# A streaming encoder layer on 8 cores: cache staging, transposes and the sample's buffers rearranged at the two ends of the run

## The edit

- In Z, main tiles 2 and 3 (the third and fourth) transpose by DMA, and the last tile, 31, transposes on TensorE. P is as before (the condition for dmaT loses an upper bound that cut nothing off).
- stage_C loads the cached band keys into four parts of tg (the gate buffer of the sample's parity) in place of qkn, is recorded ahead of the sample's projection, and takes the window cache first. The cache's key and value slots are others.
- The sample's dense stage has its own buffers sA, sM and sT, placed in the W_in piece of columns 0 to 511, which nothing reads after the sample's q projection.
- The last tile's gate projections are recorded behind the sample's projection; tail_from lies one tile earlier; the copies of the cache to the outputs wait on tile 30's residual buffer and not on tile 31's. TAIL_BOOST is 0.0 and so moves nothing.

```diff
@@ build @@
+    def slb(kt):
+        if kt >= SB:
+            return [NT - 5, NT - 4, NT - 3, NT - 2, NT - 6][kt - SB] % RB_
+        return kt % RB_
+
+    def sla(kt):
+        if kt >= SB:
+            return (NT - 3 if kt == SB + 3 else NT - 2) % RA_
+        return kt % RA_
...
-        t["dmaT"] = t["kind"] == "main" and 4 <= t["n"] < NT
+        t["dmaT"] = t["kind"] == "main" and t["n"] >= 4
+        t["dmaZ"] = t["kind"] == "main" and t["n"] >= 2
...
-                if t["dmaT"]:
+                if t["dmaZ"] and t["n"] < NT - 1:
                     dmaT(actT[:, hf * 512:(hf + 1) * 512], src[:, hf * 512:(hf + 1) * 512], sres[hf],
                          ["actT_a" if hf == 0 else "actT_b"])
                     continue
...
@@ stage_Zs @@
-        lo, hi = ["actT_a"], ["actT_b"]
-        pairm = t1[:, 512:640]
+        ri = WPIECES.index((0, 512))
+        dead = W_in[ri].rearrange("p c n -> p (c n)")
+        sA, sM, sT = dead[:, 0:1024], dead[:, 1024:2048], dead[:, 2048:3328].bitcast(F32)
+        WR = [f"W_in_r{ri}"]
...
+        lo, hi = ["sA_a"], ["sA_b"]
+        pairm = sT[:, 512:640]
...
-        bank, bres = sdense(W_ow, "W_ow", lambda k_: actT[:, k_ * 128:k_ * 128 + 64], ra, 4)
-        gate(0, bank, bres, t1[:, 0:512], ["t1_0"])
+        bank, bres = sdense(W_ow, "W_ow", lambda k_: sA[:, k_ * 128:k_ * 128 + 64], ra, 4)
+        gate(0, bank, bres, sT[:, 0:512], ["sT_0"])
...
@@ stage_C @@
+        cst = tg[samp["li"] % 2]
+        sl = sla(SB + 3)
+        S.ins("pool", "dma_start", out=qkn[:, 1024:1152], in_=ckw[:, :], w=["qkn_ka"], dma=("ccKw", 1))
         for i in range(4):
-            sl = (SB + i) % RB_
-            off, rres = regions[i]
-            S.ins("pool", "dma_start", out=qkn[:, off:off + 512], in_=ckb[i * 128:(i + 1) * 128, :], w=[rres],
-                  dma=(f"ccK{i % 3}", 1))
+            S.ins("pool", "dma_start", out=cst[:, i * 512:(i + 1) * 512], in_=ckb[i * 128:(i + 1) * 128, :],
+                  w=[f"tg{samp['li'] % 2}_{i}"], dma=(f"ccK{i}", 1))
...
@@ order of the tail @@
-        if t["n"] == NT - 3:
+        if t["n"] == NT - 4:
             S.tail_from = S.n
+            S.boosted = [(c_, samp["li"]) for c_ in "PCA"]
...
     A(t)
-    P(t, "gh")
-    P(samp, "xqz")
-    issue_pload(samp)
     S.cur = ("C", samp["li"])
     for _ in stage_C():
         pass
+    P(samp, "xqz")
+    issue_pload(samp)
+    P(t, "gh")
     A(samp)
     Z(t)
-    cache_copies([f"xb{t['li'] % NXB}"])
+    cache_copies([f"xb{(t['li'] - 1) % NXB}"])
     P(samp, "gh")
     Z(samp)
```

More of the change, by code:

```diff
@@ L25 @@
 MARGIN = 1.5
+TAIL_BOOST = 0.0
 WPIECES = [(2304, 2816), (1792, 2304), (512, 768), (1280, 1792), (0, 512), (768, 1280), (2816, 3328),
@@ L113 @@
     LIMIT = None
+    boosted = ()
     def op(self, eng, fn, r=(), w=(), dma=None, cost=0.3, lat=0.0, arr=0.0):
@@ L227, in reschedule @@
             if o.order >= self.tail_from:
-                o.prio = self.n + 4000.0 - o.path
+                o.prio = self.n + 4000.0 - o.path - (TAIL_BOOST if o.tag in self.boosted else 0.0)
         finish = {}
@@ L646, in stage_P @@
         kvout = (kind == "sample") or (kind == "main" and t["n"] >= NT - 4)
-        sa, sbn = vt % RA_, vt % RB_
+        sa, sbn = sla(vt), slb(vt)
         r0 = (t["n"] - (NT - 4)) * 128 if kind == "main" else 0
@@ L835, in stage_A @@
                 if mixer == "A":
-                    sl = kt % RA_
+                    sl = sla(kt)
                     for hh in range(2):
@@ L842, in stage_A @@
                 else:
-                    sl = kt % RB_
+                    sl = slb(kt)
                     for hq in range(4):
@@ L973, in stage_Zs, with own @@
         par = t["li"] % 2
-        lo, hi = ["actT_a"], ["actT_b"]
-        pairm = t1[:, 512:640]
+        ri = WPIECES.index((0, 512))
+        dead = W_in[ri].rearrange("p c n -> p (c n)")
+        sA, sM, sT = dead[:, 0:1024], dead[:, 1024:2048], dead[:, 2048:3328].bitcast(F32)
+        WR = [f"W_in_r{ri}"]
+        first = [True, True, True]
+        def own(i_):
+            if first[i_]:
+                first[i_] = False
+                return WR
+            return []
+        lo, hi = ["sA_a"], ["sA_b"]
+        pairm = sT[:, 512:640]
         for hf in range(2):
             S.ins("dve", "tensor_tensor", out=pairm[:, hf * 64:(hf + 1) * 64], in0=ident[:, 0:64], in1=ident[:, 64:128],
-                  op=ALU.add, r=["ident"], w=["t1_1"])
+                  op=ALU.add, r=["ident"], w=["sT_1"] + own(0))
         def tr4(src, sres, half):
@@ L982, in tr4 @@
             S.group("pe", [("transpose", (trz[:, c * 128:(c + 1) * 128], src[:, c * 128:(c + 1) * 128], ident[:]), {})
-                           for c in range(4)], r=sres + ["ident"], w=[tres] + (hi if half else lo))
+                           for c in range(4)], r=sres + ["ident"], w=[tres] + (hi if half else lo) + own(1))
             o_ = half * 512
             dres = hi if half else lo
-            S.ins("act", "copy", actT[:, o_:o_ + 256], trz[:, 0:256], r=[tres], w=[dres[0] + "0"], est=0.4)
-            S.ins("dve", "tensor_copy", out=actT[:, o_ + 256:o_ + 512], in_=trz[:, 256:512], r=[tres], w=[dres[0] + "1"],
+            S.ins("act", "copy", sA[:, o_:o_ + 256], trz[:, 0:256], r=[tres], w=[dres[0] + "0"], est=0.4)
+            S.ins("dve", "tensor_copy", out=sA[:, o_ + 256:o_ + 512], in_=trz[:, 256:512], r=[tres], w=[dres[0] + "1"],
                   est=0.3)
@@ L1002, in stage_Zs @@
         ra = ra + lo
-        bank, bres = sdense(W_ow, "W_ow", lambda k_: actT[:, k_ * 128:k_ * 128 + 64], ra, 4)
-        gate(0, bank, bres, t1[:, 0:512], ["t1_0"])
-        bank, bres = sdense(W_ob, "W_ob", lambda k_: actT[:, k_ * 128 + 64:k_ * 128 + 128], ra, 4)
+        bank, bres = sdense(W_ow, "W_ow", lambda k_: sA[:, k_ * 128:k_ * 128 + 64], ra, 4)
+        gate(0, bank, bres, sT[:, 0:512], ["sT_0"])
+        bank, bres = sdense(W_ob, "W_ob", lambda k_: sA[:, k_ * 128 + 64:k_ * 128 + 128], ra, 4)
         gate(1, bank, bres, bank, [bres])
[L1007 to L1010, removed]
+        S.ins("dve", "tensor_tensor", out=sM[:, 0:512], in0=bank, in1=sT[:, 0:512], op=ALU.add, r=[bres, "sT_0"],
+              w=["sM_0"])
+        rb_ = tr4(sM[:, 0:512], ["sM_0"], 1) + hi
+        bank, bres = sdense(W_out, "W_out", lambda k_: sA[:, 512 + (k_ % 4) * 128 + (k_ // 4) * 64:
                                                             512 + (k_ % 4) * 128 + (k_ // 4) * 64 + 64], rb_, 8)
@@ L1013, in stage_Zs @@
               r=[bres, xres], w=[xres])
[L1014 to L1017, removed]
+        S.ins("act", "copy", sM[:, 512:1024], X, r=[xres], w=["sM_1"], est=0.6)
+        rc = tr4(sM[:, 512:1024], ["sM_1"], 0) + lo
+        S.ins("act", "activation", out=sT[:, 0:256].bitcast(BF16), in_=X, func=AF.Square, accum_out=stq[:, 8:9],
+              r=[xres], w=["sT_0", "st_h"], est=0.8)
         sb_, sbr = next_mm()
-        S.ins("pe", "matmul", sb_[:, 0:1], pairm, stq[:, 8:9], start=True, stop=True, r=["t1_1", "st_h"], w=[sbr], est=0.3)
+        S.ins("pe", "matmul", sb_[:, 0:1], pairm, stq[:, 8:9], start=True, stop=True, r=["sT_1", "st_h"], w=[sbr], est=0.3)
         S.ins("dve", "tensor_scalar", out=stq[:, 10:11], in0=sb_[:, 0:1], scalar1=4.0 / 1024.0, scalar2=4.0 * EPS,
@@ L1023, in stage_Zs @@
               r=["st_h2", "mhalf"], w=["st_rh"])
-        bank, bres = sdense(W_pg, "W_pg", lambda k_: actT[:, (k_ % 4) * 128 + (k_ // 4) * 64:
+        bank, bres = sdense(W_pg, "W_pg", lambda k_: sA[:, (k_ % 4) * 128 + (k_ // 4) * 64:
                                                           (k_ % 4) * 128 + (k_ // 4) * 64 + 64], rc, 8)
-        S.ins("act", "activation", out=t1[:, 0:512], in_=bank, func=AF.Tanh, scale=stq[:, 9:10], r=[bres, "st_rh"],
-              w=["t1_0"], est=0.69)
+        S.ins("act", "activation", out=sT[:, 0:512], in_=bank, func=AF.Tanh, scale=stq[:, 9:10], r=[bres, "st_rh"],
+              w=["sT_0"], est=0.69)
         bank, bres = sdense(W_pl, "W_pl", lambda k_: pT[par][:, k_ * 128:k_ * 128 + 64], [f"pT{par}"], 2)
-        S.ins("dve", "scalar_tensor_tensor", out=bank, in0=t1[:, 0:512], scalar=1.0, in1=bank, op0=ALU.add, op1=ALU.mult,
-              r=["t1_0", bres], w=[bres])
+        S.ins("dve", "scalar_tensor_tensor", out=bank, in0=sT[:, 0:512], scalar=1.0, in1=bank, op0=ALU.add, op1=ALU.mult,
+              r=["sT_0", bres], w=[bres])
         S.ins("dve", "scalar_tensor_tensor", out=X, in0=bank, scalar=0.5, in1=X, op0=ALU.mult, op1=ALU.add,
@@ L1037, in stage_C @@
     def stage_C():
-        regions = [(0, "qkn_qa"), (512, "qkn_qb"), (1152, "qkn_kb"), (0, "qkn_qa")]
+        cst = tg[samp["li"] % 2]
+        sl = sla(SB + 3)
+        S.ins("pool", "dma_start", out=qkn[:, 1024:1152], in_=ckw[:, :], w=["qkn_ka"], dma=("ccKw", 1))
         for i in range(4):
-            sl = (SB + i) % RB_
-            off, rres = regions[i]
-            S.ins("pool", "dma_start", out=qkn[:, off:off + 512], in_=ckb[i * 128:(i + 1) * 128, :], w=[rres],
```

(13 more changed lines are left out.)

## The program it belongs to

```python
u = rms_norm(h, g_in) @ w_in                      # 5376 columns: qA kA vA zA qB kB vB zB gate_A gate_B
# q and k of both mixers: RMSNorm per head; oa, ob = band_attention(...)
branch_a = (oa * jax.nn.silu(za)) @ w_o_win
branch_b = (ob * jax.nn.silu(zb)) @ w_o_band
h = h + (jax.nn.sigmoid(ga) * branch_a + jax.nn.sigmoid(gb) * branch_b) @ w_out
gate = jax.nn.sigmoid(rms_norm(h, g_ple) @ w_ple_gate)
return h + gate * (p @ w_ple)
...
kb_all = jnp.concatenate([ck_band, kb], axis=1)   # the sample attends to its cache and to its own rows
```

## Where the time went without the edit

| what | us |
|---|---|
| median of 3 runs | 1203.56 (1203.21 to 1204.15) |
| the profiled execution's own time | 1204.35 |
| its span on the slowest core (core 0) | 1202.8 |
| spans of the other seven cores | 1197.3 to 1199.3 |
| PE busy, core 0 | 1148.1 (95%) |
| DVE, ACT, POOL busy, core 0 | 719.0, 647.0, 469.7 |
| PE busy within the 28 us from 1175 to the end | 15.07 |

### One profiled run, no edit

The page is one execution under the profiler, slowest core; times in us unless marked ns, Lnnn a source line. Parts: engine busy times, 40 slices in busy tenths (PEclk is TensorE's granted clock), DMA queues, the critical chain, the costliest instruction groups (busy, mean ns, idle before and its releaser), DMA issues.

```text
span 1202.8 us, 22087 instructions; the slowest of 8 cores (1197.3 to 1202.8 us)
## 1 busy us (share of the span) xinstructions
PE 1148.1 (95%) x8113; PEld 567.5 (47%) x8265; DVE 719.0 (60%) x1667; ACT 647.0 (54%) x993; POOL 469.7 (39%) x514
## 2 busy tenths in 40 slices
PE   5799999999999999999999999999999999999895
PEld 2445554544444444444444444444444444444452
DVE  2665757465656555665665556656665557666743
ACT  2576555555554555565555555555555555655451
POOL 3742323433444334434443334334433344453530
PEclk9899999999999999999999999999999999999997
DMA  9999422233343343333433333334434334344473
GB/s 183 207 178 171 75 64 53 69 66 68 83 83 75 81 83 75 69 63 83 87 74 79 86 79 76 61 73 85 79 78 82 79 79 87 74 91 101 101 90 95
DMA packets 170476, 107.10 MB, mean 89 GB/s; under 512 B 149056, under 2 KB 154304, under 8 KB 167904
## 3 DMA queue, kind: packets, MB, share of 16 engines
q1 hardware_dynamic: 152832, 71.56, 25.5%
q0 software_dynamic: 17536, 34.12, 18.0%
HBM read 80.83 MB, written 21.50 MB: 85 GB/s over the span
## 4 chain that ended last, share of the span: by engine, by line
PE 91%; DMA 3%; DVE 3%; issue 2%; POOL 1%; ACT 1%; DVEq 0%; ACTq 0%; SPq 0%; POOLq 0%
PE psmm L203 80%; PE pss L203 6%; PE pso L203 5%; DMA xb<-xe 1%; POOL st L190 1%; DMA identb<-ident 1%; DVE qkn L190 0%; DVE st L190 0%; DMA qkn<-ckb 0%; DVE psmm L190 0%; DVE xb L190 0%; DVE ET L190 0%; DVE stq L190 0%; ACT ET L190 0%; DMA actT<-mbuf 0%
## 5 line engine op out<-in xcount | busy, mean ns | idle before, releaser
L203 PE MATMUL psmm<-W_in,xT 128*128 128x512 bf16 (+2 forms) x2729 | 628.8, 370 | 11.7 <-issue 7.7
L203 PEld LDWEIGHTS psmm<-W_in,xT 128*128 128x128 bf16 (+1 forms) x2848 | 251.8, 98 | 249.1 <-issue 13.9
L190 POOL TENSOR_TENSOR st<-st,mhalf 128x8 f32<-128x8 f32 (+1 forms) x174 | 227.4, 1312 | 167.9 <-DVE st L190 164.7
L190 ACT ACTIVATE ET<-pss 128x1024 bf16<-128x1024 f32 (+1 forms) x220 | 221.5, 1007 | 123.0 <-PE pss L203 120.9
L190 ACT ACTIVATE tg<-psmm,st 128x512 bf16<-128x512 f32 x130 | 88.8, 687 | 162.3 <-PE psmm L203 162.3
L190 POOL TENSOR_TENSOR zs<-ont,zs 128x256 bf16<-128x256 f32 (+1 forms) x130 | 88.0, 677 | 205.3 <-DVE ont L190 202.9
L203 PE MATMUL psmm<-W_pg,actT 128*128 128x512 bf16 (+1 forms) x516 | 120.4, 391 | 4.0 <-DVE qkn L190 3.0
L203 PE MATMUL psmm<-W_out,actT 128*128 128x512 bf16 (+1 forms) x521 | 119.2, 384 | 1.5 <-DVE actT L190 0.8
L190 ACT ACTIVATE scr<-psmm 128x512 f32<-128x512 f32 (+1 forms) x137 | 70.5, 517 | 68.7 <-PE psmm L203 49.8
L190 DVE TENSOR_TENSOR ET<-ET,tabAs 128x1024 bf16<-128x1024 bf16 (+1 forms) x66 | 44.8, 679 | 96.8 <-ACT ET L190 95.9
L190 DVE SCALAR_TENSOR_TENSOR psmm<-t1t,psmm 128x512 f32<-128x512 f32 x65 | 42.4, 693 | 94.7 <-PE psmm L203 90.2
(11 more groups left out here) (109 smaller groups left out, 1229.5 us busy)
## 6 DMA issues: line engine op xcount, KB each, us to landing
y<-xb SPq DMA_DIRECT2D x32, 512.0 KB, 2.8
xb<-xm SPq DMA_DIRECT2D x29, 512.0 KB, 3.7
W_in<-w_in POOLq DMA_DIRECT2D x10, 1024.0 KB, 26.9
xT<-xmT POOLq DMA_DIRECT2D x28, 256.0 KB, 3.9
xb<-xe POOLq DMA_DIRECT2D x2, 1536.0 KB, 13.1
pT<-pmT POOLq DMA_DIRECT2D x32, 64.0 KB, 3.0
W_out<-w_out POOLq DMA_DIRECT2D x2, 1024.0 KB, 62.3
W_pg<-w_pg POOLq DMA_DIRECT2D x2, 1024.0 KB, 58.1
```

The costliest lines, as they stand in the source:

```text
L190: inst = getattr(e, method)(*[_res(a_) for a_ in args], **{k_: _res(a_) for k_, a_ in kw.items()})
L203: last = getattr(e, m)(*[_res(a_) for a_ in a], **{k_: _res(a_) for k_, a_ in k.items()})
```

## Measured

Run time stayed within half a per cent, down by 0.39%.

The changed kernel takes 1198.91 us (median of 6 runs, 1197.45 to 1200.09) against 1203.64 us before: a ratio of 0.9961, 95% interval 0.9952 to 0.9971, or 4.7 us less. Executions in a slower state, in which the cores of a die run at a lower granted clock, are left out of the ratios and of the means over cores.

What follows compares the result with a forecast made beforehand. PE bounds the kernel from tile to tile, chains bound its end. 1203.6 - 2.5 (early transposes) + 1.4 (last tile's transposes) - 5 (load of cached keys and holes) = 1197.5 us, between 1193 and 1202.

Steps and rivals of the forecast that it cites:

- Early transposes: Near the start, tiles 2 and 3 in Z: moving 12 groups of 0.23 us off PE saves about 2.5 us.
- The last tile's transposes: In the tail, six groups back on PE: 1.4 us more, in a tail with room for part of it.
- Staging, order and own buffers, 5 us: At the end: 4.1 us for the load of cached keys and about 1 us of the holes come off.
- 4.1 us on the load of cached keys: At the end, the load into qkn is on the chain; staged in the gate buffer, it can run earlier, saving 4.1 us.
- The holes at the end: Last 28 us: with its own buffers, the sample's dense stage and the last tile's fill each other's holes, saving about 1 us.
- a tail valued at 3.6 us net: The tail: 5 us off for load and holes, less 1.4 us for the last tile's transposes, 3.6 us faster.

## Review

### Why the prediction was right, and which of its terms were not

The forecast was 1197.5 us, and the kernel takes 1198.9, 4.7 us less than before. **The main cause is the move of two early tiles' transposes from TensorE to DMA: alone it took the kernel from 1203.8 to 1200.9 us (ratio 0.9976, 0.9965 to 0.9987), and it shortens the way from tile 1's store to tile 7's by 2.7 to 3.0 us on every core.** What remains comes from the last tile's transposes going the other way.

- **Early transposes: right, and slightly undersized.** I took 12 groups of 0.23 us, 2.8 us, from an engine that is busy throughout, and let 2.5 of it reach the end. Between the stores of tiles 1 and 7 PE's busy time on core 0 fell by 2.9 us (201.55 to 198.68), and the way by 3.0 us. In that stretch PE has other tiles' work, so the landing of the DMA transposes (2.4 us at the least) stood in nobody's way, and the gain is still there 18 tiles later, with 0.4 us more.
- **The last tile's transposes: wrong sign.** I added 1.4 us for six groups back on PE. The price was about right in the new order of the tail (with that tile by DMA, PE's busy time from tile 25's store to the last matmul falls by 1.9 us on the mean core; in the old order it hardly shows, 198.7 against 198.9 us), but it was the wrong thing to count. Put back by DMA in the changed kernel, the tile made it 1201.5 us; moved to TensorE in the old kernel, beside the early transposes, it made 1197.8 us out of 1200.9. So it gives 2.6 to 3.4 us. In the old order the gain is idle time of PE that goes: a wait of 2.7 or 3.3 us ahead of an earlier tile's product vanished on all cores. Waits of 2.7 and 1.9 us for a DMA transpose had also stood in the two longest tails, 214.4 and 212.0 us, where the other six had 208.2 to 209.6; they are about half of what those tails were longer by, and 1.0 us at most is left of them. The slowest core is what is timed, and it gains more than the others: over all executions the mean core's span falls by 0.5 us for this move in the new order, and by some 2.2 us in the old. How much belongs to the transposes themselves and how much to the order that the scheduler makes for them stays open.
- **Staging, order and own buffers, 5 us: wrong.** With the transposes as in the changed kernel and nothing else of it, the time is 1197.8 us (0.9948, 0.9933 to 0.9963), no worse than with all of it (0.9961, 0.9952 to 0.9971). The step that failed is the reading of the chain of waits. It showed 4.1 us on the load of cached keys, and I took them off the end. But in just these 4.11 us PE was busy for 3.94, at full clock, as this row of busy times for that stretch of the kernel before shows (length, PE, PEld, DVE, ACT, POOL, clock, DMA):

```profile
1161.15:1165.26 4.11, 3.94 (x45) 2.03 (x42) 2.22 (x9) 2.69 (x5) 1.18 (x2) 1.00 1.01 108
```

  The sample's attention did begin some 12 us earlier (its first scores at 1141.48 us and not 1153.98 on core 1), and no time came of it: the new tail without the early transposes took 1203.1 us, not told apart from before. So the wait on the chain was not time that could be taken off: the full engine was idle for 0.17 us of it. What the staging gives apart from the order and the buffers, no run shows. (Within the new order it can't simply be dropped: with the keys staged in qkn again the kernel took 1217.5 us. There PE waited 10.8 us for the window cache, whose load ran beside the earlier copies of the cache; that these held it up was not tested by itself.)
- **The holes at the end: filled, and opened again earlier.** I counted on about 1 us of them. PE's busy time in the last 28 us rose from 15.07 to 19.65 us, and the waits of 1.59, 0.79 and 1.56 us in the sample's dense stage fell to 0.28. The sample's own buffers did have a part in that: with shared ones these waits are 1.09, 1.12 and 1.51 us on every core. But with its own buffers PE waits 2.16 and 1.38 us some 50 us before its last matmul, while the sample's projections are normed on DVE and POOL, and with shared ones, in the order that the scheduler then makes, it doesn't on any core. So the time is the same, 1198.9 us with own buffers and 1198.5 with shared ones. Over the whole tail PE's idle time fell by 2.6 us on the mean core against the kernel before, but its busy time rose by as much (198.2 to 200.8 us). With only the transposes moved, the same products and transposes took 198.9 us, and with the whole change but shared buffers 199.2; why the own buffers go with more busy time was not found.

That the total was near is in part luck, since two errors cancelled: a tail valued at 3.6 us net gave 0.7 alone (0.9993, 0.9983 to 1.0004) and 1.8 us on top of the early part (0.9961 against 0.9976, at the edge of what these intervals tell apart), by a mechanism that I had booked as a cost.

### What to carry to other kernels

Where one engine is full, take work off it, and count that directly; where the profile's chain of waits passes through another engine or a DMA, first look at what the full engine does in that very stretch before taking the wait off the end. In steady state a DMA transpose hides behind other tiles' work, but in the last tiles of a kernel timed by its slowest core, a few tenths of a microsecond on TensorE can be cheaper than a transfer that one or two cores in eight get late. A wait that is closed in one place of a full stretch can come back in another, so compare the idle time of the whole stretch, on all cores and not only on the slowest. Moving a bulk copy earlier asks for a look at the small loads that will then stand beside it.

### What the runs showed of the hardware that I had not expected

- A 32 KB load took 16.1 us to land beside two copies of 896 KB, where the same load takes 2.1 us in the kernel before. The loads came from GpSimd's queue and the copies from SyncE's. The Trainium skill, "Trainium Kernel Development and Optimization", section "Key Constraints", says that DMAs issued from the SP, ACT and POOL queues run on the same 16 DMA engines and interleave; that run agrees, by those 16.1 us.
- In the kernel before, PE stood idle for 2.98 or 2.99 us ahead of 16 W_pg products on every core. On five cores they then took 5.31 us, with a granted clock of 0.92 from 1128 to 1150 us (2.4 GHz, and 1.2 GHz in a part of it); on the other three they took 3.63 us after the same wait, at 1.00. In the old kernel with only the transposes moved (two early tiles by DMA, the last one on TensorE) that wait is gone, and the clock is 1.00 in that stretch on all eight cores. So an idle microsecond near the end can cost more than itself, and does so on some cores and not on others.
- A DMA transpose of a tile's operand took 2.4 us from issue to landing at the median of the kernel before, and up to 5.2 us. In the changed kernel one (kbT out of qkn) took 5.6 us and stood on the chain, while the tail loaded the cache (DMA share 0.60 from 1100 to 1140 us, 0.43 before); that the loads made it late was not tested.
